# Two row sums of squares moved from ScalarE to VectorE in the opening of an encoder step

### What does this kernel compute?

```python
def rmsnorm(x, g):
    xf = x.astype(jnp.float32)
    y = xf * lax.rsqrt(jnp.mean(xf * xf, axis=-1, keepdims=True) + EPS)
    return (y * g.astype(jnp.float32)).astype(x.dtype)

def sqrelu_mlp(h, w_up, w_down):
    a = jax.nn.relu(h @ w_up)
    return (a * a) @ w_down

...
    for i in range(DEPTH):
        h = rmsnorm(x, norm_mix[i])
        if i % 2 == 0:
            # trailing means over 2, 4, 8, 16 rows minus the row, per group of 256
            # channels, then a 256x256 matmul per group
            dx, new_pool = pool_mixer(h, pool_hist, pos0, w_pool, pool_scale)
        else:
            dx, new_conv = conv_mixer(h, conv_hist, w_conv_in, conv_w, w_conv_out)
        x = x + dx
        x = x + sqrelu_mlp(rmsnorm(x, norm_mlp[i]), w_up[i], w_down[i])
```

### What was edited?

Tiles 6 and 7 get a new step `pool_sum` (letter `H`) on VectorE: one instruction multiplies the tile by itself and leaves the row sum in `ss`; its products go into the tile's `h0` buffer, which is overwritten afterwards. It waits for the tile's load and for the band matmuls that read that buffer. ScalarE leaves out its square for these tiles; logarithm and exponential wait for VectorE's sum, and they stand behind ScalarE's first two up steps (`uu`), where before the whole norms of tiles 6 and 7 stood ahead of them. In VectorE's order one group addition (`m`) moves ahead of the scalings of tiles 6 and 7, and the two sums come between.

```diff
--- before.py
+++ after.py
@@ -374,6 +374,8 @@
     for tick in range(-2, n + 3):
         mlp = 0 if tick < 3 else 4 if tick < 7 else 8
         if tick + 2 < n and POOL_ORDER[tick + 2] != HALO:
+            if summed_on_dve(POOL_ORDER[tick + 2]):
+                seq.append(("pool_sum", POOL_ORDER[tick + 2]))
             seq.append(("pool_h", POOL_ORDER[tick + 2]))
         if -2 <= tick < 3:
             xloads(*[[2, 3], [4], [5], [6], [7]][tick + 2])
@@ -465,6 +467,8 @@
     if kind == "pool_h":
         r["r0"] = 1
         r["hp" if h_on_pool(s[1]) else "h0"] = 1
+    elif kind == "pool_sum":
+        r["ps"] = 1
     elif kind == "npool":
         r["np"] = 1
     elif kind == "norm":
@@ -493,11 +497,15 @@
     return r
 
 
+def summed_on_dve(t):
+    return t in (6, 7)
+
+
 def h_on_pool(t):
     return t in (18,0,1,2,3,4,5)
 
 
-WHO = {"pe": "pe", "bk": "pe", "dv": "dve", "av": "act", "r0": "act", "h0": "dve", "hp": "pool", "np": "dve",
+WHO = {"pe": "pe", "bk": "pe", "dv": "dve", "av": "act", "r0": "act", "h0": "dve", "hp": "pool", "np": "dve", "ps": "dve",
        "rn": "act", "hb": "pool", "sm": "dve", "relu": "act", "uu": "act", "yy": "act", "ys": "dve", "w": "pool", "st": "sp",
        "pf": "pool", "po": "sp", "rf": "act", "fin": "dve", "ht0": "sp", "ht1": "sp", "ht2": "sp"}
 
@@ -511,7 +519,7 @@
         return ["pe", "act"]
     if kind in ("piece", "prep"):
         return ["sp", "pool"] if kind == "piece" or s[3] == 0 else ["pool"]
-    if kind in ("pool_weights", "pool_weights_s", "sums"):
+    if kind in ("pool_weights", "pool_weights_s", "sums", "pool_sum"):
         return ["dve"]
     if kind == "pool_state":
         return ["sp", "pool"]
@@ -543,7 +551,7 @@
 LETTERS = {"xload": "x", "first_loads": "y", "piece": "w", "pool_scale": "q", "pool_weights": "p", "pool_weights_s": "v",
            "pool_state": "s", "small_loads": "l", "pool_h": "h", "pool_band": "b", "pool_mix": "m", "npool": "o",
            "norm": "n", "turn": "t", "up": "u", "down": "d", "down_halo": "a", "halo_sum": "k", "cin": "c",
-           "cout": "g", "final": "f", "prep": "P", "prep_out": "O", "fetch": "F", "product": "r", "sums": "z", "scaled": "e"}
+           "cout": "g", "final": "f", "prep": "P", "prep_out": "O", "fetch": "F", "product": "r", "sums": "z", "pool_sum": "H", "scaled": "e"}
 
 
 FIRST = {
@@ -553,11 +561,11 @@
              "udddduuuuudddduuadduuuddddd"],
     },
     "dve": {
-        0: ["vpbbvpbmmmmmmbbbmmmtttmmthhmbbbmhmmmmmdddddttbdddvvtttmhhdddddhdbhbbhmmmmbmdmmmmbddddtttdd",
+        0: ["vpbbvpbmmmmmmbbbmmmtttmmtmHHhhbbbmhmmmmmdddddttbdddvvtttmhhdddddhdbhbbhmmmmbmdmmmmbddddtttdd",
             "dddtmmthhobbhhmmddddddddoddddbbtmmmmddddotmmdddddddddtdttddddddddddadddddd"],
     },
     "act": {
-        0: ["hhhqbbhhhhbnnbnnbbhhuuhuuuuuubbbnnnnhhnbuuuuuuuuhhhbbbbnuuuunnbnnhhuhuuuhuuuubbnnbbuuuuuuuuuuuunnnu"],
+        0: ["hhhqbbhhhhbnnbnnbbuuhhhuuuuuubbbnnnnhhnbuuuuuuuuhhhbbbbnuuuunnbnnhhuhuuuhuuuubbnnbbuuuuuuuuuuuunnnu"],
     },
     "pool": {
         4: ["hhhwwnnwnnwwwwwwwnsnnnwwnwwwwnnnnnPPPnnPPPPPPnnnPPP"],
@@ -749,6 +757,7 @@
     in_ht = [sem(f"in_ht{b}") for b in range(NHB)]
     halos = [s for s in seq if s[0] == "down_halo"]
     in_first = [sem(f"in_first{k}") for k in range(8)]
+    dve_ss = sem("dve_ss")
     dve_sum, pool_pf, out_mix = sem("dve_sum"), sem("pool_pf"), sem("out_mix")
     dve_hl = sem("dve_hl")
     in_slot = [sem(f"in_slot{x}") for x in range(NSLOT)]
@@ -1151,6 +1160,15 @@
         def stats(rows, t, ni, done):
 
             col = stat_col(t, ni)
+            if ni == 0 and summed_on_dve(t):
+                e.wait_ge(dve_ss, due("ps", ("pool_sum", t)))
+                e.activation(out=sd[0:rows, col:col + 1], in_=ss[0:rows, col:col + 1], func=AF.Ln,
+                             bias=epsb[0:rows, 0:1], scale=1.0 / D).then_inc(act_st, 1)
+                e.wait_ge(act_st, n_st[0] + 1)
+                n_st[0] += 1
+                e.activation(out=rs[0:rows, col:col + 1], in_=sd[0:rows, col:col + 1], func=AF.Exp,
+                             scale=-0.5).then_inc(done, 1)
+                return
             if squared[0]:
                 e.wait_ge(act_ps, squared[0])
             e.activation(out=junk[0:rows, :], in_=X[0:rows, t, :], func=AF.Square,
@@ -1273,6 +1291,13 @@
                 else:
                     e.tensor_scalar(out=h0_of(t)[0:rows, :], in0=X[0:rows, t, :], scalar1=rs[0:rows, t:t + 1],
                                     scalar2=1.0, op0=ALU.mult, op1=ALU.mult).then_inc(dve_h0, 1)
+            elif kind == "pool_sum":
+                t = s[1]
+                e.wait_ge(in_x[t], 16)
+                for half in range(2):
+                    e.wait_ge(pe_ps, due("pe", ("pool_band", t - 3, half)))
+                e.scalar_tensor_tensor(out=h0_of(t), in0=X[:, t, :], scalar=1.0, in1=X[:, t, :], op0=ALU.mult,
+                                       op1=ALU.mult, accum_out=ss[:, t:t + 1]).then_inc(dve_ss, 1)
             elif kind == "npool":
                 t = s[1]
                 if t == 15:
```

### What did one profiled run look like?

How to read it: one execution, slowest core, us unless ns; L and a number is a source line. 1 busy time by engine, 2 the same in 40 slices (tenths; PEclk the granted TensorE clock), 3 DMA queues, 4 the chain that set the end, 5 groups by cost and what they waited for, 6 DMA issues and landing times.

```text
span 1300.4 us, 27306 instructions; the slowest of 8 cores (1294.2 to 1300.4 us)
## 1 busy us (share of the span) xinstructions
PE 1259.9 (97%) x8648; PEld 808.1 (62%) x8648; DVE 764.8 (59%) x1236; ACT 581.7 (45%) x1171; POOL 497.3 (38%) x672
## 2 busy tenths in 40 slices
PE   5899999999999999999999998999999999999996
PEld 3665667666766666654544444666666666666663
DVE  4677535444555545468888877655454546455766
ACT  6876544334333456642222235733333333334654
POOL 4626555433442221145655516451344334510000
PEclk9899999999999999999999999999999999999999
DMA  8661455354342611344443514862434263512222
GB/s 262 209 195 64 131 178 188 122 159 147 123 155 66 202 44 34 64 117 154 134 139 122 182 58 107 212 161 67 147 122 141 80 207 122 159 57 90 82 82 114
DMA packets 101064, 168.92 MB, mean 130 GB/s; under 512 B 43400, under 2 KB 68744, under 8 KB 100928
## 3 DMA queue, kind: packets, MB, share of 16 engines
q1 hardware_dynamic: 100928, 167.18, 41.0%
HBM read 122.21 MB, written 35.48 MB: 121 GB/s over the span
## 4 chain that ended last, share of the span: by engine, by line
PE 93%; ACT 3%; DVE 1%; issue 1%; DMA 0%; POOL 0%; ACTq 0%; DVEq 0%; SPq 0%; POOLq 0%
PE ps L1036 33%; PE ps L1058 28%; PE ps L1132 14%; PE ps L1071 5%; PE ps L1083 5%; PE ps L1143 4%; ACT junk L1156 2%; PE ps L1008 1%; PE ps L987 1%; PE ps L1021 1%; ACT aT L1212 1%; ACT relu L1201 0%; DMA X<-xin 0%; ACT sd L1159 0%; PE ps L1096 0%
## 5 line engine op out<-in xcount | busy, mean ns | idle before, releaser
L1345 DVE TENSOR_TENSOR X<-ps,X 128x512 f32<-128x512 f32 x441 | 304.6, 691 | 359.9 <-PE ps L1058 359.7
L1036 PE MATMUL ps<-hT,ring 128*128 128x256 bf16 (+1 forms) x4032 | 483.8, 273 | 0.1
L1036 PEld LDWEIGHTS ps<-hT,ring 128*128 128x128 bf16 x4032 | 395.0, 98 | 101.0 <-issue 1.7
L1058 PE MATMUL ps<-ring,aT 128*128 128x512 bf16 x1764 | 423.4, 380 | 5.1 <-DVE aT L1333 2.6
L1201 ACT ACTIVATE relu<-ps 128x512 f32<-128x512 f32 (+2 forms) x320 | 177.6, 555 | 443.7 <-PE ps L1036 417.1
L1058 PEld LDWEIGHTS ps<-ring,aT 128*128 128x128 bf16 x1764 | 171.9, 98 | 163.8 <-issue 10.6
L1507 POOL TENSOR_SCALAR ring<-stage,gcolsb 128x256 bf16<-128x256 f32 x320 | 160.2, 519 | 252.4 <-DMA stage<-wst 128.7
L1212 ACT ACTIVATE aT<-relu 128x512 bf16<-128x512 f32 (+2 forms) x320 | 188.1, 588 | 34.5 <-PE ps L1083 5.4
L1132 PE MATMUL ps<-hT,ring 128*128 128x512 bf16 (+2 forms) x960 | 193.3, 358 | 0.1
L1371 DVE TENSOR_TENSOR X<-ps,X 128x512 f32<-128x512 f32 x216 | 137.9, 683 | 43.6 <-PE ps L1083 40.4
L1132 PEld LDWEIGHTS ps<-hT,ring 128*128 128x128 bf16 x960 | 93.7, 98 | 95.2 <-issue 1.5
(11 more groups left out here) (84 smaller groups left out, 808.6 us busy)
## 6 DMA issues: line engine op xcount, KB each, us to landing
stage<-wst SPq DMA_DIRECT2D x152, 512.0 KB, 4.8
wmix<-outb SPq DMA_DIRECT2D x28, 896.0 KB, 4.9
ring<-wmix SPq DMA_DIRECT2D x49, 512.0 KB, 4.7
X<-xin SPq DMA_DIRECT2D x18, 512.0 KB, 8.7
y<-yo SPq DMA_DIRECT2D x18, 512.0 KB, 2.7
X<-wst SPq DMA_DIRECT2D x8, 512.0 KB, 8.2
wpf<-w_pool SPq DMA_DIRECT2D x2, 512.0 KB, 9.9
hT<-hb SPq DMA_TRANSPOSE x37, 3.1
```

The lines of the kernel that those rows point to most:

```text
L1036: mm = e.matmul(bank(kb)[:, 256 * x:256 * x + n], w_sup_of(ci, fb // 2)[:, d, (fb % 2) * 128:(fb % 2) * 128 + 128], hT[:, d, c0:c0 + n], s ...
L1058: mm = e.matmul(bank(kb), sup_operand(it, m)[:, k, :], w_mix_of(ci, m)[:, k, :], start=opens_bank(s) and k == 0, stop=k == 3, skip_group_c ...
L1345: e.tensor_tensor(out=x, in0=bank(kb), in1=x, op=ALU.add).then_inc(dve_ps, 1)
```

### How fast was the old version?

| | |
|---|---|
| time, median of 3 | 1322.13 us (1300.2 to 1322.72) |
| the profiled execution's own time | 1301.91 us |
| its span, slowest of 8 cores | 1300.4 us (1294.2 to 1300.4) |
| TensorE (PE) busy | 1259.9 us, 97% |
| VectorE (DVE) busy | 764.8 us, 59% |
| ScalarE (ACT) busy | 581.7 us, 45% |
| GpSimd (POOL) busy | 497.3 us, 38% |
| share of the chain that ended last, TensorE | 93% |
| share of that chain, ScalarE | 3% |
| share of that chain, VectorE | 1% |

### What happened to the run time?

Change in run time: +0.19%.

The changed kernel took 1301.93 us (median of 9 executions, 1301.18 to 1303.31). The kernel before, run beside it, took 1300.34 us (median of 9). The ratio is 1.0019, with a 95% interval of 1.001 to 1.0027. So the change made the kernel slower by 1.3 to 3.5 us: clear of the noise, far under 2%.

What follows compares the result with a forecast made beforehand. TensorE, busy 97% of the span, was taken as the bound, so only its opening idle gaps could matter. Terms summed to 0 to +1.5 us, likeliest +1.0, on 1301.9 us: 1303 us, range 1298 to 1324 us.

Steps and rivals of the forecast that it cites:

- The squares sit in slack: Ahead of ScalarE's first relu, where it waits 0.85 us for TensorE anyway: removing about 2.5 us of squares uses only slack.
- What is left behind two relus costs about 1.0 us: Logarithms and exponentials, about 0.5 us per tile, behind two relus delay later relus and the copy TensorE awaits by about 1.0 us.
- VectorE has 39.24 to 41.64 us free for the sums, and they cost ScalarE nothing: VectorE's two multiplications, about 1.6 us each, fit where its scaling of tiles 6 and 7 (2.40 us) stood.
- The scaled tiles come just ahead of their band matmuls: VectorE's scaled tiles 6 and 7 come some 3 us later, at about 44 and 45 us, still before TensorE needs them.
- strongest way to a slower end: Scaled tiles miss their band matmuls, TensorE stands some 3 us more, later evictions and transposes shift: 1308 us.

### Why was the prediction wrong?

It forecast 1303 us, a loss of 0 to 1.5 us, likeliest 1.0 us, "no change that can be seen". The measured 1301.93 us lies in its range, but the change can be seen: 1.0019 of the time before, 1.0010 to 1.0027, a loss of about 2.5 us. Two terms were missing from its sum, a wait of ScalarE for VectorE and TensorE's clock. The main cause is the place of the two norms. They were moved out of a stretch in which ScalarE had time to spare into one in which every microsecond delays TensorE, and there ScalarE also stands waiting for VectorE's second sum. ScalarE's eviction of pooled data, which TensorE waits for, came 2.18 us later after the first relu (11.64 instead of 9.46 us, medians over the cores), and the pauses that this adds on TensorE are followed by its lower clock on seven cores instead of one.

**The squares sit in slack: right.** Ahead of its first relu ScalarE waited for TensorE anyway. With both squares left out and nothing else changed, the kernel took 1.0002 of the time before (0.9987 to 1.0018), and the eviction was at 9.46 us still.

**What is left behind two relus costs about 1.0 us: right, a little high.** With the logarithms and exponentials moved behind the relus and no sums anywhere, the eviction came 0.81 us later. With whole norms moved there it came 3.54 us later, so in this stretch ScalarE's time passes through one for one.

**VectorE has 39.24 to 41.64 us free for the sums, and they cost ScalarE nothing: wrong, and this is the step that failed.** The sums could not start where the scaling had stood. They stand behind a copy, which waits for TensorE, and an addition, and on core 7, the slowest one, they began at 41.01 us. The prediction took 1.6 us for each. On core 7 the first took 1.22 us and the second 2.05 us, beside a weight copy of GpSimd that took 1.65 instead of 1.02 us; over the cores the first took 1.22 to 1.72 us and the second 2.04 or 2.05 us. So the second sum was done after 44 us, and ScalarE waited 0.9 to 1.4 us for it, by core, ahead of the tile's logarithm. By an estimate 0.8 us of core 7's 1.23 us is the longer second sum (2.05 - 1.22), the rest the late start. That wait was a term of the sum, and it was set at zero. Its size is the difference between the changed kernel and the one with the sums left out: 1.37 us. With a third relu put into the wait, the eviction came 0.89 us earlier.

**The scaled tiles come just ahead of their band matmuls: off, without consequence.** They came late, and TensorE waited 0.7 to 1.2 us for them, by core. The prediction made that its strongest way to a slower end. With the sums run as extra work in the kernel before, TensorE waited 0.5 to 1.5 us on every core, and the time was 0.9994 of before (0.9983 to 1.0005). That pause comes out of the longer one behind it, since ScalarE is the one that finishes last.

**The clock was missing from the sum.** Before, one core of eight ran TensorE at a lowered clock for part of the stretch near 50 us; in the changed kernel seven did. The changed kernel itself shows what that cost: its 61st relu, at about 200 us, came 160.37 us after the first on the one core without the fall, and 162.00 to 162.41 us on the other seven. That is 1.6 to 2.0 us; up to 0.4 us of it is a later eviction on some cores, and counted from each core's own eviction 1.25 to 1.7 us are left for the clock. With the sums left out, where all cores have the eviction within 0.04 us of each other, two cores with one such fall were 1.5 us later at the 61st relu than the three without, and three with a longer one 2.5 us. In the three kernels where ScalarE's stretch was that of before (before itself, sums added, squares left out) 1 of 24 cores had the fall, in the four where it was longer 26 of 32. The Trainium skill, "TensorE: Matmul & The Clock Gate", section "What's actually happening", says that a gate in front of the array's clock follows how busy the engine has been; the falls behind these pauses agree. The sum of the pauses alone does not decide it on one core: in the changed kernel the core without the fall had waited 3.7 us in that stretch, as much as core 7, which had it.

**From 3.7 us to about 2.5 us.** By the 61st relu the median core was 3.7 us later (162.22 - 158.55), and at the last relu still 3.5 us; the mean over the eight cores was 3.2 and 2.6 us later. The timed loss is 0.0019 of 1300 us, 2.5 us. Part of the delay is made good by falls of the clock that the kernel before had and the changed one had not: between 800 and 845 us five cores before, two after. On core 7 the 61st relu came 2.2 us later than before (162.28 against 160.05 us) but the last one 0.4 us earlier (1240.10 against 1240.52 us); from 835 to 855 us its mean granted clock was 0.91 before and 1.00 after. That the time is that of the slowest core does not explain the difference. Over the executions with spans listed by core (26 of the kernel before, beside the experiments, and 9 of the changed one), the slowest core lost 3.0 us on average (1300.73 - 1297.76), and the median core 2.7 us (1298.6 - 1295.9). So the 3.5 us of the profiled pair overstates the typical core's loss.

### What carries over to other kernels?

Idle time of an engine is only worth something where that engine ends a wait: look at the idle time right ahead of its next use before work is taken off it, and at whether it then runs without a pause before work is put there. When a step is handed to another engine, the wait for it is a term of its own: take its start from what stands ahead of it in that engine's order, and its duration from a stretch in which the other engines work as they will then. A pause of TensorE can cost twice, once as the pause and once in the clock behind it.

### What was not expected of the hardware?

What a lowered clock costs in one place can be given back far away. In the kernel with the new order alone (whole norms of tiles 6 and 7 behind the two relus, no sums on VectorE) the 61st relu came 5.75 us later than before (164.30 - 158.55), but the last relu only 3.8 us later (1240.18 against 1236.36 us after the first). Two cores of that kernel in the stretch from 450 to 470 us (stretch, its length, PE busy and instructions, granted clock, share of the DMA engines, GB/s):

```profile
core 1: us, PE busy (x), PEclk, DMA share, GB/s
...
450.00:470.00 20.00, 19.05 (x193) 1.00 0.30 93
...
core 2: us, PE busy (x), PEclk, DMA share, GB/s
...
450.00:470.00 20.00, 19.02 (x182) 0.91 0.29 99
```

Seven cores of eight before, and all eight of the changed kernel, show 0.91 there; with the new order alone only core 2 does. TensorE is busy for the same 19 us either way. The kernel before shows the price by itself: from the 121st to the 161st relu its seven cores with the fall took 122.78 us, and the one without it 121.11 us. That is 1.7 of the 1.9 us that the kernel with the new order alone got back. A fall of the clock in one place comes or stays away with a shift of a few microseconds earlier in the kernel; what decides it is not settled here. So a gain or loss of 2 us on one core has to be looked for in the whole trace, and on all cores.
